# Reordering the start of the first projection and the last x block at the entry of the FFN

**Profile.** One profiled execution on the slowest core, in us unless ns is written; L12 is line 12 of the kernel. 1 busy time (PEld: TensorE's weight loads), 2 busy tenths in 40 slices (PEclk: granted clock), 3 DMA queues, 4 the chain that ended last, 5 costly groups with the idle time before them and its releaser, 6 DMA issues.

```text
span 2104.5 us, 24220 instructions
## 1 busy us (share of the span) xinstructions
PE 2065.0 (98%) x9582; PEld 1718.7 (82%) x9582; DVE 1355.9 (64%) x1377; ACT 1099.2 (52%) x1260; POOL 557.8 (27%) x293
## 2 busy tenths in 40 slices
PE   8999999999999999999999999999999999999999
PEld 6888777888888888888888888878888888888887
DVE  4786878955888358873442333478738984389832
ACT  6677565644555445554544444555545554455542
POOL 3676730022000420014454444410040003400033
PEclk9999999999999999999999999999999999999999
DMA  7543454556565565645566665556466555655554
GB/s 235 165 131 111 141 207 166 177 178 222 180 213 177 190 210 196 232 158 177 176 202 190 190 187 190 172 196 243 154 214 218 176 184 190 240 179 187 189 191 161
DMA packets 208273, 394.29 MB, mean 187 GB/s; under 512 B 11296, under 2 KB 21536, under 8 KB 208160
## 3 DMA queue, kind: packets, MB, share of 16 engines
q1 hardware_dynamic: 207872, 392.21, 55.4%
q10 hardware_dynamic: 288, 0.53, 0.1%
HBM read 390.60 MB, written 2.10 MB: 187 GB/s over the span
## 4 chain that ended last, share of the span: by engine, by line
PE 89%; issue 4%; DVE 4%; ACT 2%; POOL 1%; DMA 0%; DVEq 0%; SPq 0%; ACTq 0%; POOLq 0%
PE pair L636 14%; PE pair L638 14%; PE pair L637 14%; PE pair L711 9%; PE pair L713 9%; PE pair L712 9%; PE pair L696 5%; PE pair L698 5%; PE pair L697 5%; PE tbank L726 2%; DVE w_lo L1535 1%; DVE pair L1688 1%; ACT w_hi L1110 1%; POOL cv L602 1%; DMA w_raw<-in_w_in 0%
## 5 line engine op out<-in xcount | busy, mean ns | idle before, releaser
L1110 ACT ACTIVATE w_hi<-w_raw 128x1024 fp32r<-128x1024 f32 x608 | 641.9, 1059 | 649.8 <-PE pair L638 407.1
L590 POOL TENSOR_TENSOR w_lo<-w_raw,w_hi 128x1024 fp32r<-128x1024 f32 x192 | 475.4, 2477 | 1531.7 <-ACT w_hi L1110 1531.6
L1535 DVE TENSOR_TENSOR w_lo<-w_raw,w_hi 128x1024 fp32r<-128x1024 f32 x416 | 534.2, 1285 | 499.0 <-ACT w_hi L1110 498.3
L711 PE MATMUL pair<-w_hi,xT_hi 128*128 128x512 f32 x880 | 342.6, 389 | 2.8 <-DVE w_lo L1535 2.8
L713 PE MATMUL pair<-w_hi,xT_lo 128*128 128x512 f32 x880 | 342.4, 389 | 0.0
L712 PE MATMUL pair<-w_lo,xT_hi 128*128 128x512 f32 x880 | 342.4, 389 | 0.0
L1110 ACT ACTIVATE w_hi<-s_raw 128x1536 fp32r<-128x1536 f32 x154 | 229.2, 1488 | 165.5 <-PE pair L713 120.9
L1535 DVE TENSOR_TENSOR w_lo<-s_raw,w_hi 128x1536 fp32r<-128x1536 f32 x154 | 269.9, 1762 | 60.2 <-ACT w_hi L1110 60.0
L636 PE MATMUL pair<-w_hi,yT_hi 128*128 128x512 f32 x704 | 274.6, 390 | 0.0
L638 PE MATMUL pair<-w_hi,yT_lo 128*128 128x512 f32 x704 | 274.0, 389 | 0.0
L637 PE MATMUL pair<-w_lo,yT_hi 128*128 128x512 f32 x704 | 273.9, 389 | 0.0
(11 more groups left out here) (179 smaller groups left out, 2613.9 us busy)
## 6 DMA issues: line engine op xcount, KB each, us to landing
w_raw<-in_w_down SPq DMA_DIRECT2D x176, 512.0 KB, 4.2
w_raw<-in_w_up SPq DMA_DIRECT2D x110, 512.0 KB, 6.4
w_raw<-in_w_gate SPq DMA_DIRECT2D x110, 512.0 KB, 3.7
w_raw<-in_sc_in SPq DMA_DIRECT2D x96, 512.0 KB, 3.8
s_raw<-in_w_gate SPq DMA_DIRECT2D x44, 768.0 KB, 8.0
s_raw<-in_w_up SPq DMA_DIRECT2D x44, 768.0 KB, 8.0
w_raw<-in_w_in SPq DMA_DIRECT2D x52, 512.0 KB, 3.9
w_raw<-in_w_out SPq DMA_DIRECT2D x32, 512.0 KB, 3.5
```

The costliest lines, as they stand in the source:

```text
L590: nc.gpsimd.tensor_tensor(w_lo[at], raw(o), w_hi[at].bitcast(F32), ALU.subtract).then_inc(w_lo_pool, 1)
L711: nc.tensor.matmul(b, x_hi(k, t), w_hi[:, r, kk, :], start=(first[t] and kk == 0), stop=False)
L1110: nc.scalar.activation(w_hi[:, o % RING, tiles_of(o), :], raw(o), ACT.Copy).then_inc(w_hi_ready, 1)
L1535: nc.vector.tensor_tensor(w_lo[at], raw(o), w_hi[at].bitcast(F32), ALU.subtract).then_inc(w_lo_dve, 1)
```

**Starting point.**

- time, median of 3 runs: 2104.96 us (2104.64 to 2107.4)
- profiled execution, its own time: 2106.28 us
- its span: 2104.5 us
- TensorE (PE) busy: 2065.0 us, 98%
- VectorE (DVE) busy: 1355.9 us, 64%
- ScalarE (ACT) busy: 1099.2 us, 52%
- GpSimd (POOL) busy: 557.8 us, 27%

**Task.**

```python
def rms_norm(x, g):
    x32 = x.astype(jnp.float32)
    y = x32 * lax.rsqrt(jnp.mean(x32 * x32, axis=-1, keepdims=True) + RMS_EPS)
    return (y * g.astype(jnp.float32)).astype(x.dtype)

def swiglu_ffn(h, w_gate, w_up, w_down):
    return (jax.nn.silu(h @ w_gate) * (h @ w_up)) @ w_down

for layer in range(DEPTH):
    h = rms_norm(x, mix_norm_g[layer])
    ...            # even layer: z = h @ w_in, split into conv, gate, q, k, v
    h = rms_norm(x, ffn_norm_g[layer])
    x = x + swiglu_ffn(h, w_gate[layer], w_up[layer], w_down[layer])
```

**Patch.** In the first projection each weight slot is used in three passes: its four x-high by weight-high matmuls, its four x-low by weight-high, its four x-high by weight-low; the waits for x's lows and the weight's low stand ahead of the pass that uses them. 26 matmuls on a constant tile are put before and behind the first transposes. The first x block is loaded in two token halves ahead of the weights, and the identity and the gains are loaded apart from the rest of their tensors. ScalarE makes the first x highs ahead of the weight highs, VectorE splits the first x block ahead of the weight lows, and slot 1's low goes from GpSimd to VectorE. In the first unit of each FFN the split of the last x block, the squares and the statistics stand later in the orders of VectorE and ScalarE.

```diff
-            self.operand(True, self.slots % 2 == 1 and not on_vector)
+            self.operand(True, self.slots % 2 == 1 and not on_vector and self.slots > 1)
...
+            for t in range(TT):
+                sp.dma_start(xs[:, t, blk(0)], x_in[tok(t), blk(0)]).then_inc(x0_loaded[t], 16)
+            load_first(0)
+            load_first(1)
+            load_x(1)
+            load_first(2)
+            load_first(3)
+            load_x(2)
+            load_first(4)
+            load_x(3)
...
-            pe.wait_ge(tables_loaded, 16)
-            x_arrived(0)
+            def warm(n):
+                for _ in range(n):
+                    nc.tensor.matmul(pairs[0][0][:, 0:P], ones[:, :], ones[:, :], start=True, stop=True)
+
+            pe.wait_ge(ones_ready, 1)
+            warm(14)
+            pe.wait_ge(ident_loaded, 16)
+            for t in range(TT):
+                pe.wait_ge(x0_loaded[t], 16)
+                transposes(("x", 0, 0, t), [xs[:, t, k * P:(k + 1) * P] for k in range(BK)])
+            warm(12)
             x_arrived(1)
+            def slots_by_part(job, block, q0, q1):
+                s0, pair, _ = JOB[job]
+                pe.wait_ge(hi_ready, HIGH[("x", 0, block, TT - 1)] + 1)
+                for q in range(q0, q1):
...
+                    parts = [(kk, t) for kk in range(SLOT_K) for t in range(TT)]
+                    pe.wait_ge(w_hi_ready, s + 1)
+                    for kk, t in parts:
+                        nc.tensor.matmul(pairs[pair][t], x_hi(SLOT_K * q + kk, t), w_hi[:, r, kk, :],
+                                         start=(q == 0 and kk == 0), stop=False)
+                    x_split(0, block)
+                    for kk, t in parts:
+                        nc.tensor.matmul(pairs[pair][t], x_lo(SLOT_K * q + kk, t), w_hi[:, r, kk, :],
+                                         start=False, stop=False)
+                    low_done(pe, s)
+                    for kk, t in parts:
+                        mm = nc.tensor.matmul(pairs[pair][t], x_hi(SLOT_K * q + kk, t), w_lo[:, r, kk, :],
+                                              start=False, stop=(q == SD - 1 and kk == SLOT_K - 1))
+                    mm.then_inc(w_used, 1)
...
             for b in range(NJ):
-                x_split(0, b)
-                slots("g0", 2 * b, 2 * b + 2, x_hi, x_lo, last=SD)
+                slots_by_part("g0", b, 2 * b, 2 * b + 2)
...
# ScalarE, start
-            act.dma_start(tables[:, :], tables_in).then_inc(tables_loaded, 16)
-            act.dma_start(cols[:, :], cols_in).then_inc(cols_loaded, 16)
-            highs(0, 1)
-            for b in range(NJ):
+            act.dma_start(ident, tables_in[:, 0:P]).then_inc(ident_loaded, 16)
+            act.dma_start(cols[:, 0:DWW], cols_in[:, 0:DWW]).then_inc(gains_loaded, 16)
+            x_highs(0, 0)
+            highs(0, 2)
+            x_highs(0, 1)
+            highs(2, 4)
...
# VectorE, start
-            lows(0, 1)
             for b in range(NJ):
                 x_split(0, b)
-                lows(max(2 * b, 1), 2 * b + 1)
+                lows(2 * b, 2 * b + 2)
...
# ScalarE, first unit of an FFN (norm is set there)
                 highs(o + 4, o + 7)
-                if norm is not None:
-                    x_highs(norm, NJ - 1)
-                    x_squares(NJ - 1)
                 highs(o + 7, o + 8)
...
                 highs(o + 8, o + 9)
                 if norm is not None:
+                    x_highs(norm, NJ - 1)
+                highs(o + 9, o + 12)
+                if norm is not None:
+                    x_squares(NJ - 1)
+                highs(o + 12, o + 16)
+                if norm is not None:
                     norm_root(norm)
...
# VectorE, first unit of an FFN
                 lows(o + 5, o + 7)
-                if norm is not None:
-                    x_split(norm, NJ - 1)
                 dve.wait_ge(t_made, 4 * n + 2)
                 remake(n, 3, 2, 1, 2)
...
                 lows(o + 8, o + 9)
                 if norm is not None:
-                    norm_stats(norm)
+                    x_split(norm, NJ - 1)
...
-                lows(o + 14, o + 17)
+                lows(o + 14, o + 16)
+                if norm is not None:
+                    norm_stats(norm)
+                lows(o + 16, o + 17)
```

More of the change, by code:

```diff
@@ L390, in encoder_kernel @@
         x_loaded = [sem(f"x_loaded{b}") for b in range(NJ)]
+        x0_loaded = [sem(f"x0_loaded{t}") for t in range(TT)]
+        gains_loaded = sem("gains_loaded")
         cols_loaded = sem("cols_loaded")
+        ident_loaded = sem("ident_loaded")
         tables_loaded = sem("tables_loaded")
@@ L499, in _, with load_x, load_first @@
             first = w_in.rearrange("(k p) n -> p k n", p=P)
-            for b in range(NJ):
+            def load_x(b):
                 sp.dma_start(xs[:, :, blk(b)],
                              x_in.rearrange("(t p) n -> p t n", p=P)[:, :, blk(b)]).then_inc(x_loaded[b], 16)
-                load_slot(b, first[:, SLOT_K * b:SLOT_K * (b + 1), ds(CC, NB)])
-            load_job(JOB["g0"][0] + NJ, w_in, SLOT_K * NJ, SD - NJ, CC)
+            def load_first(s):
+                place_free(s)
+                load_slot(s, first[:, SLOT_K * s:SLOT_K * (s + 1), ds(CC, NB)])
+            for t in range(TT):
[8 more added lines that the diff above has]
+            load_x(3)
+            for s in range(5, SD):
+                load_first(s)
             load_job(JOB["a0"][0], w_in, 0, SD, 0)
@@ L749, in x_arrived @@
                 x_transposes(0, b)
-            pe.wait_ge(tables_loaded, 16)
-            x_arrived(0)
-            x_arrived(1)
+            def warm(n):
[8 more added lines that the diff above has]
+            warm(12)
+            x_arrived(1)
+            def slots_by_part(job, block, q0, q1):
+                s0, pair, _ = JOB[job]
+                pe.wait_ge(hi_ready, HIGH[("x", 0, block, TT - 1)] + 1)
+                for q in range(q0, q1):
+                    s = s0 + q
+                    r = s % RING
+                    parts = [(kk, t) for kk in range(SLOT_K) for t in range(TT)]
[12 more added lines that the diff above has]
+                    mm.then_inc(w_used, 1)
             def keys_of(t):
@@ L1187, in read_pair @@
                 ins.then_inc(pair_read[pair], 1)
-            act.dma_start(tables[:, :], tables_in).then_inc(tables_loaded, 16)
-            act.dma_start(cols[:, :], cols_in).then_inc(cols_loaded, 16)
-            highs(0, 1)
-            for b in range(NJ):
+            act.dma_start(ident, tables_in[:, 0:P]).then_inc(ident_loaded, 16)
[4 more added lines that the diff above has]
+            highs(2, 4)
+            act.dma_start(cols[:, DWW:NCOLS], cols_in[:, DWW:NCOLS]).then_inc(cols_loaded, 16)
+            act.dma_start(tables[:, P:2 * P + SEQ], tables_in[:, P:2 * P + SEQ]).then_inc(tables_loaded, 16)
+            x_squares(0)
+            for b in range(2, NJ):
                 x_highs(0, b)
-                highs(max(2 * b, 1), 2 * b + 2)
-                x_squares(b)
+                highs(2 * b, 2 * b + 2)
+                x_squares(b - 1)
+            x_squares(NJ - 1)
             norm_root(0)
@@ L1265, in _ @@
             act.wait_ge(rstd_ready, 1)
+            act.wait_ge(cols_loaded, 16)
             read_pair("g0", ACT.Sigmoid, gated)
@@ L1415, in unit @@
                 if norm is not None:
+                    x_highs(norm, NJ - 1)
+                highs(o + 9, o + 12)
+                if norm is not None:
+                    x_squares(NJ - 1)
+                highs(o + 12, o + 16)
+                if norm is not None:
                     norm_root(norm)
-                highs(o + 9, o + 10)
-                highs(o + 10, o + 13)
-                highs(o + 13, o + 17)
+                highs(o + 16, o + 17)
                 if norm is not None:
@@ L1693, in _ @@
             nc.vector.memset(junk[:, 0:2], 0.0).then_inc(pad_ready, 1)
-            dve.wait_ge(cols_loaded, 16)
-            lows(0, 1)
+            dve.wait_ge(gains_loaded, 16)
             for b in range(NJ):
                 x_split(0, b)
-                lows(max(2 * b, 1), 2 * b + 1)
+                lows(2 * b, 2 * b + 2)
+            dve.wait_ge(cols_loaded, 16)
             norm_stats(0)
@@ L1766, in score_rows @@
                 keys = P if t == 0 else SEQ
+                if hh == 0:
+                    dve.wait_ge(tables_loaded, 16)
                 if hh >= 2:
```

**After the run.** The edit hardly moved the run time (-0.19%).

In rounds shared by both kernels the changed kernel took 2103.82 us in the median of 20 runs (2099.98 to 2108.76), the kernel before 2107.35 us (2104.3 to 2113.74). The ratio is 0.9981, interval 0.9973 to 0.999: a gain of 4.0 us (2.1 to 5.7) by that ratio, 3.5 us between the medians, half of the forecast 8 us or less, and the time lies above the forecast range. The profiled execution of the changed kernel took 2106.77 us, its span 2105.0 us. Runs of one kernel spread by 9 us here, and they do so with the mean granted clock of TensorE that each run lists; this turns out to be the point.

The account below looks back on a forecast made before the run. The prediction took TensorE, 98% busy once the first projection runs, to bound the kernel. 2104.96 - 4.2 (start) - 3.7 (FFN entry) gave about 2097 us, range 2093 to 2102 us.

Parts of the forecast that it names:

- the first matmul would begin at about 11 us: Start: second x block lands at 9.5 us, eight transposes follow, first projection matmul at about 11 us instead of 13.41 us.
- the first block end at 16.2 us: Start: with the engine at speed, the first projection block ends at 16.2 us instead of 20.4 us, 4.2 us gained.
- the 5.16 us of the sum: Start: the first block's 24 matmuls at 0.215 us each, after a first matmul at about 11 us.
- The matmuls at the lower pace: Start of the kernel before: nine matmuls in 3.09 us, some 0.34 us each against 0.215 us.
- 3.7 of the 5.7 us of waits at the FFN entries: FFN entry: TensorE waits 2.8 us for weight lows and 2.9 us for a snapshot sum; 3.7 us gained.
- should shift along: Convolution and attention stage: paced by other engines too, but begins from TensorE's results, so moves earlier with the start.
- the rival: Mixer stage: its other engines take up the start's lead; filled FFN-entry kernel within 1 us of filled changed kernel; no chance given.
- The strongest way to miss: Start slow again, FFN lateness only moved on: 1.5 and 1 us gained, 2102.5 us, no measurable gain; chance of same 0.15.
- The busy share of 98%: Whole kernel after the first projection starts: TensorE 98% busy bounds it, so only its idle time can be saved.
- 4.2 and 3.7 us: Forecast gains: 4.2 us at the start, 3.7 us at the FFN entries, taken off 2104.96 us.

Follow-up runs that it names:

- the changed kernel with filler: The changed kernel plus constant matmuls on TensorE ahead of the long waits between 90 and 270 us: 2103.68 us, ratio 0.998 to the kernel before.

**Why the prediction was wrong.**

The main cause of the outcome: the change takes 7.2 us of TensorE's waiting and slow running out of the trace, 3.9 us at the start and 3.3 us (2.0 and 1.3) at the two FFN entries, but only 4.0 us (2.1 to 5.7) arrive, because TensorE then runs more of the kernel at the lower of its two clock levels: in the convolution and attention stage behind the start and, in some executions, at the first FFN entry. The mean granted clock was 0.9956 over 20 runs of the changed kernel and 0.9965 over 55 of the kernel before in the later rounds (difference 0.0001 to 0.0016), and each 0.001 goes with about 2 us. At equal clock, by parallel straight lines through the runs of both kernels, the change is worth 5.7 us (5.2 to 6.2). With constant matmuls in that stage's waits, in both kernels, the clocks were alike (0.9971 and 0.9973), and the same change was worth 5.9 us (4.9 to 6.9).

- **That the first matmul would begin at about 11 us, with the second x block's load as its gate, and the first block end at 16.2 us: right, and the end in part by luck.** It began at 10.75 us, behind transposes that had waited 0.46 us for that load, and the block ended at 16.31 us, 4.1 us earlier. Its 24 matmuls took 5.56 us and not the 5.16 us of the sum, and the earlier beginning made up for most of it. The matmuls at the lower pace in the kernel before were also miscounted: seven, not nine, begin in the first 3.09 us, so 0.44 us each and not 0.34, and seventeen in the next 3.87 us. The constant matmuls had brought the engine to speed: without the 26 constants the first eight took 3.53 us in place of 1.93 us, and the lead 50 us later was 1.4 us in place of 3.9 us. The lead varies by execution, as the old start does: in four profiles with the old start the convolution and attention stage's first transposes of its own came at 65.06 to 66.24 us, in three with the new one at 62.12 to 62.19 us, 3.6 us apart in the mean.
- **That 3.7 of the 5.7 us of waits at the FFN entries would go: slightly too much.** 3.0 us of waits went, 3.3 us between marks of the timeline. (The split of x moved behind two weight lows and a sum of weight blocks, not three lows.) With those constant matmuls in the stage ahead, the part was worth 2.4 us (1.4 to 3.4). In the first FFN TensorE's wait for the snapshot sum, which VectorE adds up from TensorE's results, 1.43 us before, became 2.03 to 2.08 us in five profiles, and in three of the five the clock fell behind it. With that stretch, the new entry took 58.9 us in place of 57.3 us, against 59.3 us before: nearly the whole gain of the first entry. The changed kernel's own profile does not have it.
- **That the convolution and attention stage behind the start "should shift along": this step failed.** It shifted along in work, but not in clock. With the new start alone the stage began 3.9 us earlier and the kernel took 2106.39 us, a ratio of 0.9998 (0.9987 to 1.0009), at a mean clock lower by 0.0016 (0.0005 to 0.0026), which is worth 2 to 3 us. In the profiled executions of the changed kernel and the kernel before, the stage with the output projection lost 11.9 us of clock instead of 3.4 us and became 7.7 us longer; these two are far apart in clock, and typical runs differ by less. That the other engines of the stage had taken the lead up, the rival, was refuted: at equal clock the start alone was worth 3.5 us (2.6 to 4.4), and with those constant matmuls in the stage as much (2.4 to 4.6).
- **The strongest way to miss was looked for in the wrong places.** It had TensorE slow again at the end of the start, which did not happen, and VectorE's lateness moved on at the FFN entry, which happened only in part. The trace of the kernel before could have warned: TensorE was busy for 214 of the 234 us between 66 and 300 us, and the granted clock there was 0.99, the only long stretch below 1.00. The busy share of 98%, from which the prediction took that only idle time can be saved, counts matmuls at the lower clock as busy.
- **The time before was taken as one number.** The prediction took 4.2 and 3.7 us off a median of three runs, 2104.96 us, which is near the fast end of what the kernel does: over 20 runs in the rounds of the comparison its median was 2107.35 us, from 2104.3 to 2113.74 us.

The Trainium skill, "TensorE: Matmul & The Clock Gate", Part 1, states that the lower clock is the default, that activity releases it, and that the number of slow matmuls at a kernel's start varies from run to run. The traces agree: in four profiles with the old start two, five, six and eight matmuls of the first projection ran at 0.42 us or more before the pace rose to 0.23 us. In the middle of the kernel the traces vary as well: a wait of 2.07 us for the snapshot sum was followed by the slow stretch in one profile and by full speed in another, and one of 2.88 us by full speed in the profile of the kernel before and by matmuls 0.43 us apart in that of the changed kernel.

What stays open: why an earlier start makes the low stretches more frequent. The start alone ran at 0.9949, the changed kernel without its constants at 0.9962, before at 0.9965, and of these two only the first differs clearly from before. How the lower clock of the changed kernel divides between the convolution and attention stage and the first FFN entry is not shown either, as the mean clock holds both. And of the 7.2 us, 4.0 arrived and some 1.7 us are explained by 0.0009 of clock at 1.9 us for each 0.001; the 1.5 us that remain lie within the interval of the gain. At equal clock, too, 5.7 to 5.9 us arrived and not 7.2; 0.3 us of that difference are that the pair of traces shows a lead of 3.9 us at the start where the profiles' mean is 3.6 us.

**What to carry to other kernels.**

A lead won at the start is only worth what the next stage lets through: where the granted clock of a later stretch is below 1.00 and TensorE waits in it, as for 2.0 to 2.9 us here, count the lead as uncertain by microseconds. When runs spread by more than the expected gain, list their mean clock and compare at equal clock: that gave 5.7 us (5.2 to 6.2) here, where all runs gave 4.0 us (2.1 to 5.7). Also test the two halves of a change in a kernel whose clock has been steadied. Shortening one wait can lengthen the next into one behind which the clock falls, as with the snapshot sum.

**What the runs showed of the hardware.**

The granted clock column did not show the slow start. In the kernel before it stands at 1.00 from 13.41 to 16.50 us, where seven matmuls took 3.09 us, against 3.87 us for the next seventeen. The timeline (start and duration, us) shows the change of pace, from 0.42 to 0.23 us between two starts:

```profile
14.01 0.63 PE L637 MATMUL pair<-w_lo,xT_hi 128*128 128x512 f32 x1
14.43 0.63 PE L638 MATMUL pair<-w_hi,xT_lo 128*128 128x512 f32 x1
...
16.72 0.39 PE L638 MATMUL pair<-w_hi,xT_lo 128*128 128x512 f32 x1
16.95 0.40 PE L636 MATMUL pair<-w_hi,xT_hi 128*128 128x512 f32 x1
```

The pace of the matmuls tells more there than the column.

Mean clock and time go together closely: the changed kernel's six runs at 0.997 took 2100.0 to 2101.1 us and its three at 0.993 took 2108.5 to 2108.8 us. The relation isn't exact, since runs of the kernel before at 0.994 (2113.6 to 2113.9 us) were slower than those at 0.993 (2112.4 to 2112.6 us).

With the new FFN entry alone, a wait of 2.07 us was followed by a fall, and the fall came late: some four matmuls still followed at full speed, and only then seven at half. In the changed kernel with filler the same wait, 2.07 us too, was followed by none.
